# Prompt attention on one Trainium2 core: heads taken in pairs of a small and a large query block

## Chip, cores, metric

The kernel runs on one NeuronCore of one Trainium2 chip. The metric is the device time of one execution in microseconds. It computes everything in float32.

## What is computed

One inference step of a two-layer decoder trunk, for a prompt of 1024 tokens and for 8 samples of one token each, with shared weights. Layer 0 mixes an S5 scan and four mLSTM heads; layer 1 is sparse attention: an indexer scores all keys, keeps the best 256 for each query, and eight heads attend to these. Both layers end in a squared-ReLU MLP. The part that the change touches is the attention of the prompt, cut from the reference:

```python
def dsa_block(q, qi, wi, qpos, ki_all, gather_kv):
    ...
    visible = jnp.arange(s_len)[None, :] <= qpos[:, None]
    score = jnp.where(visible[None], score, -jnp.inf)
    _, idx = lax.top_k(score, topk)
    valid = idx <= qpos[None, :, None]
    k_sel, v_sel = gather_kv(idx)
    qg = q.reshape(bsz, nq, ATT_KV_HEADS, ATT_GROUP, ATT_HEAD_DIM).astype(f32)
    att = jnp.einsum('bqgrd,bqkgd->bqgrk', qg, k_sel.astype(f32)) * (ATT_HEAD_DIM ** -0.5)
    att = jnp.where(valid[:, :, None, None, :], att, -jnp.inf)
    p = jax.nn.softmax(att, axis=-1)
    o = jnp.einsum('bqgrk,bqkgd->bqgrd', p, v_sel.astype(f32))
    return o.reshape(bsz, nq, ATT_WIDTH).astype(q.dtype)
```

A query sees only keys up to its own position. With query blocks of 128 rows, block i (0 to 7) needs i + 1 key blocks of 128.

## The kernel before, in words

The program is a list of phases, one after the other, each a block of instruction streams for the engines with a barrier behind it. The ones around the change are `phase_topk` (it finds the 256 best keys as a mask of 0 and a large negative number in `s.score[i]`, projects queries, keys and values, and turns key and value rows), `phase_attend` (prompt attention), `phase_attend_samples` (sample attention) and the output projection. The kernel gathers nothing for the prompt: it computes the scores of all visible keys and adds the mask.

`phase_attend` works on 64 pieces, each one query block i and one head h; I call such a piece a head, and its place in the order n. The list `heads` (L3000) sets the order, and all three engines walk through it. What is done for a head:

- `scores(n)` (L3025, TensorE): queries times keys into `ps_s[n % 2]`, 128 rows by 128 (i+1) columns, in one or two matmuls.
- `mask(n)` (L3082, VectorE): adds the mask while it copies to `masked[n % 2]` and takes each row's maximum; then a short follow-up (L3085) scales the maximum.
- `exps(n)` (L3123, ScalarE): exponentials in place, with their sum read out behind them (ACTIVATION_READ_ACCUMULATOR).
- `turn_probs(n)` (L3038, TensorE): i + 1 transposes into the PSUM tiles `by_dve` and `by_act`, of which there is one each.
- `copy_t(n)` on VectorE (L3093) and on ScalarE (L3132): half of the turned blocks each, to `probs_t[n % 2]`. With one block VectorE has only a memset (L3094).
- `values(n)` (L3049, TensorE): one product for each key block, summed up in `ps_o`, of which there is one. The trace lists two matmuls for each product.
- `norm(n)` (L3102, L3104, VectorE): reciprocal of the sum and the scaled copy from `ps_o` to `o_tok[n % 2]`.
- `turn(n)` (L3057, TensorE) and `out(n)` (L3138, ScalarE): the transposed result to `m.normed`.

Each engine runs its own queue in the order in which the loops at the end of each stream write it, and waits stand in that queue. `values(n)` waits for both copies of n and for `norm(n-1)` (L3047). `turn_probs(n)` waits for `exps(n)` and for both copies of n-1. `scores(n)` waits for `mask(n-2)` (L3021). The query rows are loaded in `phase_topk` (L2692) in two halves, first the rows of blocks 0 to 3 (semaphore `dma_a`), then those of blocks 4 to 7 (`dma_b`); `scores` waits for the first half at n = 0 and for the second at n = 32 (L3018).

Of the kernel before, what the change touches and what calls it, by code (L numbers as in the profile page):

```python
# [36 lines left out]
TB = T // P  # L37
# [19 lines left out]
AH = 8  # L57
# [2178 lines left out]
def score_width(i):  # L2236

    return P * (i + 1)
# [747 lines left out]
def phase_attend(m):  # L2986
# [10 lines left out]
    ps_o, ps_ot = m.ps[6], m.ps[7]  # L2997
    st = s.stat
    x = m.proj
    heads = [(i, h) for i in range(TB) for h in range(AH)]  # L3000
    n_heads = len(heads)

    def dve_blocks(i):
        return (i + 1) // 2

    with nc.Block() as block:

        @block.sync
        def _(sp):
            sp.wait_ge(m.stored.sem, m.stored.at(6 * 16))  # L3010

        @block.tensor
        def _(pe):
            def scores(n):
                i, h = heads[n]
                if n == 0:
                    pe.wait_ge(m.dma_a.sem, m.dma_a.at(16))
                if n == n_heads // 2:  # L3018
                    pe.wait_ge(m.dma_b.sem, m.dma_b.at(16))
                if n >= 2:  # L3020
                    pe.wait_ge(m.dve_a.sem, m.dve_a.at(n - 1))  # L3021
                w = score_width(i)
                for c in range(0, w, 512):
                    e = min(w, c + 512)
                    last = nc.tensor.matmul(ps_s[n % 2][:, c:e], s.q_rows[:, h, i * P:(i + 1) * P], x[:, KT1 + h // AG, c:e],  # L3025
                                            start=True, stop=True)
                last.then_inc(m.pe_a.sem, 1)

            def turn_probs(n):
                i, h = heads[n]  # L3030
                pe.wait_ge(m.act_a.sem, m.act_a.at(n + 1))
                if n >= 1:
                    pe.wait_ge(m.act_b.sem, m.act_b.at(n))
                    pe.wait_ge(m.dve_b.sem, m.dve_b.at(n))
                half = dve_blocks(i)
                for b in range(i + 1):
                    to, at = (by_dve, b) if b < half else (by_act, b - half)
                    last = nc.tensor.transpose(to[:, at * P:(at + 1) * P], masked[n % 2][:, b * P:(b + 1) * P], m.ident[:])  # L3038
                last.then_inc(m.pe_b.sem, 1)

            def values(n):
                i, h = heads[n]
                g = h // AG
                pe.wait_ge(m.act_b.sem, m.act_b.at(n + 1))
                pe.wait_ge(m.dve_b.sem, m.dve_b.at(n + 1))
                if n >= 1:
                    pe.wait_ge(m.dve_c.sem, m.dve_c.at(n))  # L3047
                for b in range(i + 1):
                    last = nc.tensor.matmul(ps_o[:, 0:DH], probs_t[n % 2][:, b], s.v_tok[:, b, g * DH:(g + 1) * DH],  # L3049
                                            start=(b == 0), stop=(b == i))  # L3050
                last.then_inc(m.pe_c.sem, 1)

            def turn(n):
                pe.wait_ge(m.dve_c.sem, m.dve_c.at(n + 1))
                if n >= 1:
                    pe.wait_ge(m.act_c.sem, m.act_c.at(n))
                nc.tensor.transpose(ps_ot[:, 0:P], o_tok[n % 2], m.ident[:]).then_inc(m.pe_d.sem, 1)  # L3057

            scores(0)
            scores(1)  # L3060
            for n in range(n_heads + 2):
                if n < n_heads:
                    turn_probs(n)
                if n + 2 < n_heads:
                    scores(n + 2)
                if 0 <= n - 1 < n_heads:
                    values(n - 1)
                if n >= 2:
                    turn(n - 2)
# [87 lines left out]
def phase_attend_samples(m):  # L3157
# [93 lines left out]
    for q in m.page_in:  # L3251
# [3 lines left out]
PHASES = [phase_load_x, phase_in0, phase_ml_front, phase_ml_chunks, phase_ml_samples,  # L3255
          lambda m: phase_out(m, "w_out0", 0), lambda m: phase_mlp(m, 0),
          phase_in1, phase_rows, phase_index, phase_topk, phase_attend, phase_attend_samples,
          lambda m: phase_out(m, "w_out1", 1), lambda m: phase_mlp(m, 1), phase_final]

# [45 lines left out]
```

## Time and profile before

| | us |
|---|---|
| median of 3 runs (2888.8 to 2890.6) | 2890.4 |
| profiled execution | 2892.7 |
| its span, first to last instruction | 2890.5 |
| prompt attention, 1786.85 to 1961.86 | 175.0 |

The profile is one execution seen by the hardware profiler. PE is TensorE's matmul pipe, PEld its weight loads, DVE is VectorE, ACT ScalarE, POOL GpSimd, SP SyncE; a q behind a name is that engine's sequencer or queue. A releaser in brackets is what ended an idle time. Matmul durations contain the drain of the array, which overlaps the next matmul; so the time that TensorE needs for a group is read from its start to the start of the next group. The granted clock is given as a share of 2.4 GHz.

### The profile page before, as it was taken

The numbers are of one execution on the slowest core, as the hardware profiler recorded it, in microseconds if no ns is written. First come the engines' busy times: TensorE is split into PE (matmuls) and PEld (weight loads), VectorE is DVE, ScalarE is ACT, GpSimd is POOL, SyncE is SP. The second block draws the span as 40 slices with busy tenths as digits, with TensorE's granted clock in tenths as the row PEclk, the third lists the DMA queues.
The fourth block names the chain that finished last, engine by engine and source line by source line (L and its number), as shares of the span: only waits on it lengthen the run. The fifth ranks groups of instructions, "written<-read, shape, count | busy, mean of one in ns | idle before, by whom it ended". The sixth has DMA issues, their size and how long they took to land. (4 is left out here: it accounts for less than half of the span.)

```text
span 2890.5 us, 42505 instructions
## 1 busy us (share of the span) xinstructions
PE 2696.4 (93%) x16417; PEld 2568.6 (89%) x16417; DVE 1194.2 (41%) x2409; ACT 573.7 (20%) x1043; POOL 969.3 (34%) x420
## 2 busy tenths in 40 slices
PE   8899867899999999999878998998999999999998
PEld 7798756799999999999847997777999999999998
DVE  6959355353112121135358974751453122121223
ACT  3010143212001010011034533540211010010112
POOL 4323301235445344444302311000344444444442
PEclk9999978799999999999978986995899999999998
DMA  6534433311111111111212223003311111111111
GB/s 195 103 78 91 114 95 88 121 44 44 51 44 44 51 44 44 51 44 43 91 29 81 86 69 117 1 1 117 102 39 49 44 51 45 44 51 44 44 51 66
DMA packets 291409, 188.41 MB, mean 65 GB/s; under 512 B 41030, under 2 KB 281290, under 8 KB 290522
## 3 DMA queue, kind: packets, MB, share of 16 engines
q1 hardware_dynamic: 262518, 173.56, 19.9%
q10 hardware_dynamic: 28772, 13.30, 3.0%
q8 instruction: 71, 1.16, 0.2%
q14 instruction: 48, 0.39, 0.0%
HBM read 151.84 MB, written 34.98 MB: 65 GB/s over the span
## 5 line engine op out<-in xcount | busy, mean ns | idle before, releaser
L390 POOL TENSOR_TENSOR w_hi<-w_raw,ones 128x1024 fp32r<-128x1024 f32 x180 | 435.3, 2419 | 1622.8 <-PE ps L399 1481.6
L392 POOL TENSOR_TENSOR w_lo<-w_raw,w_hi 128x1024 fp32r<-128x1024 f32 x180 | 500.9, 2783 | 25.9 <-issue 0.4
L399 PE MATMUL ps<-next_hi,w_hi 128*128 128x344 f32 x1920 | 420.5, 328 | 13.5 <-PEq L1924 9.0
L399 PE MATMUL ps<-out_x_hi,w_hi 128*128 128x344 f32 x1920 | 409.3, 322 | 8.1 <-DVE out_x_lo L1961 8.1
L399 PE MATMUL ps<-next_lo,w_hi 128*128 128x344 f32 x1920 | 413.2, 324 | 0.0
L399 PE MATMUL ps<-next_hi,w_lo 128*128 128x344 f32 x1920 | 410.7, 323 | 0.0
L399 PE MATMUL ps<-out_x_lo,w_hi 128*128 128x344 f32 x1920 | 409.1, 321 | 0.0
L399 PE MATMUL ps<-out_x_hi,w_lo 128*128 128x344 f32 x1920 | 406.9, 320 | 0.0
L1986 DVE TENSOR_TENSOR resid<-ps,resid 128x344 f32 (+1 forms) x240 | 108.8, 509 | 649.1 <-PE ps L399 649.1
L399 PEld LDWEIGHTS ps<-next_hi,w_hi 128*128 128x128 f32 x1920 | 329.5, 192 | 15.3 <-issue 14.3
L399 PEld LDWEIGHTS ps<-out_x_hi,w_hi 128*128 128x128 f32 x1920 | 324.7, 189 | 8.2 <-issue 8.2
L399 PEld LDWEIGHTS ps<-next_lo,w_hi 128*128 128x128 f32 x1920 | 330.7, 192 | 0.0
L399 PEld LDWEIGHTS ps<-out_x_lo,w_hi 128*128 128x128 f32 x1920 | 326.6, 190 | 0.0
L399 PEld LDWEIGHTS ps<-next_hi,w_lo 128*128 128x128 f32 x1920 | 325.5, 191 | 0.0
L399 PEld LDWEIGHTS ps<-out_x_hi,w_lo 128*128 128x128 f32 x1920 | 321.5, 189 | 0.0
L2099 DVE SCALAR_TENSOR_TENSOR relu<-ps,inv_rms 128x344 f32<-128x344 f32 x192 | 87.1, 509 | 510.1 <-PE ps L399 507.9
L2071 ACT ACTIVATE relu<-relu 128x1032 f32<-128x1032 f32 x64 | 68.4, 1069 | 1099.6 <-DVE relu L2099 1099.6
L2090 DVE TENSOR_TENSOR out_x_lo<-relu,out_x_hi 128x1032 f32 (+1 forms) x64 | 119.7, 1870 | 17.1 <-issue 12.9
L399 PE MATMUL ps<-in_x_hi,w_hi 128*128 128x344 f32 x480 | 116.3, 352 | 9.0 <-DVE in_x_lo L433 4.2
L399 PE MATMUL ps<-in_x_lo,w_hi 128*128 128x344 f32 x480 | 104.4, 327 | 0.0
L399 PE MATMUL ps<-in_x_hi,w_lo 128*128 128x344 f32 x480 | 104.0, 326 | 0.0
L399 PEld LDWEIGHTS ps<-in_x_hi,w_hi 128*128 128x128 f32 x480 | 83.1, 197 | 18.3 <-issue 16.0
(541 smaller groups left out, 2901.4 us busy)
## 6 DMA issues: line engine op xcount, KB each, us to landing
w_raw<-in_w_up SPq DMA_DIRECT2D x64, 512.0 KB, 4.0
w_raw<-in_w_down SPq DMA_DIRECT2D x64, 512.0 KB, 4.1
w_raw<-in_w_in SPq DMA_DIRECT2D x36, 512.0 KB, 4.7
resid_spill<-resid SPq DMA_DIRECT2D x2, 4128.0 KB, 14.4
ml_inputs<-in_ring SPq DMA_DIRECT2D x16, 516.0 KB, 3.0
resid<-resid_spill SPq DMA_DIRECT2D x4, 2064.0 KB, 7.3
w_raw<-in_w_out SPq DMA_DIRECT2D x16, 512.0 KB, 4.3
resid<-ml_inputs SPq DMA_DIRECT2D x8, 1024.0 KB, 8.4
```

The source lines that it names most:

```text
L390: m.nc.gpsimd.tensor_tensor(parts(hi), x, one, ALU.mult)
L392: return m.nc.gpsimd.tensor_tensor(parts(lo), x, hi, ALU.subtract)
L399: ins = nc.tensor.matmul(out[c], parts(w), parts(x[:, token_cols(c)]), start=first and n == 0, stop=last and n == 2)
L1986: last = nc.vector.tensor_tensor(x, m.ps[3 * slot + c][:, 0:CH], x, ALU.add)
L2071: nc.scalar.activation(m.relu[slot], m.relu[slot], ACT.Square)
L2090: nc.vector.tensor_tensor(flat(parts(m.h_lo[:, bass.ds(u, 1), :])), m.relu[slot], flat(m.h_hi[:, bass.ds(u, 1), :]), ALU.subtract).then_in ...
L2099: last = nc.vector.scalar_tensor_tensor(m.relu[slot][:, token_cols(c)], m.ps[3 * slot + c][:, 0:CH], 0.0, m.inv_rms[:, token_cols(c)], ALU ...
```

## The change

The order of `heads` changes. Instead of all eight heads of block 0, then those of block 1 and so on to block 7, the list goes through four kinds of pairs: blocks 0 and 7, 1 and 6, 2 and 5, 3 and 4. In each kind, for h = 0 to 7, the head of the small block comes first and then that of the large one. Since the second head is one of block 7, the wait for the second half of the query rows moves from n = 32 to n = 1. Everything else stays, the queues' order in terms of n too.

```diff
-    heads = [(i, h) for i in range(TB) for h in range(AH)]
+    heads = [(i, h) for a in range(TB // 2) for h in range(AH) for i in (a, TB - 1 - a)]
...
                 if n == 0:
                     pe.wait_ge(m.dma_a.sem, m.dma_a.at(16))
-                if n == n_heads // 2:
+                if n == 1:
                     pe.wait_ge(m.dma_b.sem, m.dma_b.at(16))
```

## Rows read from the trace of the kernel before

**Rows 1.** The page's first part: busy time of each engine, share of the span, instructions.
```profile
PE 2696.4 (93%) x16417; PEld 2568.6 (89%) x16417; DVE 1194.2 (41%) x2409; ACT 573.7 (20%) x1043; POOL 969.3 (34%) x420
```

**Rows 2.** Stretches: us, busy us of each engine, granted clock, DMA share, GB/s.
```profile
1786.80:1962.00 175.20, 171.54 (x1120) 138.01 (x1120) 113.78 (x384) 87.76 (x256) 0.00 (x0) 0.98 0.03 8
1786.80:1793.00 6.20, 5.36 (x21) 4.48 (x21) 3.08 (x22) 4.30 (x15) 0.00 (x0) 0.50 0.58 192
1793.00:1800.00 7.00, 5.98 (x37) 4.34 (x37) 5.54 (x34) 4.58 (x22) 0.00 (x0) 0.99 0.00 0
...
1500.00:1505.00 5.00, 2.42 (x15) 1.18 (x14) 3.75 (x4) 2.61 (x6) 0.29 (x1) 1.00 0.15 32
...
1769.00:1783.00 14.00, 11.78 (x59) 9.59 (x57) 1.25 (x5) 6.60 (x20) 0.00 (x0) 0.62 0.01 1
1962.50:2036.00 73.50, 58.76 (x269) 58.03 (x270) 9.34 (x18) 5.43 (x7) 0.00 (x0) 0.51 0.43 133
```

**Rows 3.** Waits in attention: who waited for whom, us in total, times, longest.
```profile
PE ps L3049 <- DVE resid L3104: 0.9, 2, 0.7
```

**Rows 4.** Timeline, largest block: start, duration, engine, line, op, [idle before, releaser].
```profile
1932.89 1.95 PE L3049 MATMUL ps<-keys,resid 128*128 128x128 f32 x16
...
1933.10 1.23 DVE L3082 CUSTOM_DVE_ANT_0 resid<-ps,score 128x1024 f32<-128x1024 f32 x1 [1.03 <-PE ps L3025]
...
1934.40 0.15 DVE L3085 TENSOR_SCALAR small<-small 128x1 f32<-128x1 f32 x1
...
1934.59 1.15 ACT L3123 ACTIVATE resid<-resid,small 128x1024 f32<-128x1024 f32 x1 [2.38 <-DVE small L3085]
1934.68 0.27 PE L3057 MATMUL ps<-ident,resid 128*128 128x128 f32 x1
...
1934.79 1.04 PE L3038 MATMUL ps<-ident,resid 128*128 128x128 f32 x8
...
1935.65 0.19 ACT L3123 ACTIVATION_READ_ACCUMULATOR resid<-resid,small 128x1 f32 x1
1935.66 1.88 PE L3025 MATMUL ps<-proj,hidden 128*128 128x512 f32 x4
...
1937.38 1.95 PE L3049 MATMUL ps<-keys,resid 128*128 128x128 f32 x16
```

**Rows 5.** Timeline, small blocks: two `turn` starts, then mask's follow-up and `norm`.
```profile
1797.34 0.27 PE L3057 MATMUL ps<-ident,resid 128*128 128x128 f32 x1
...
1798.61 0.27 PE L3057 MATMUL ps<-ident,resid 128*128 128x128 f32 x1
...
1798.70 0.15 DVE L3085 TENSOR_SCALAR small<-small 128x1 f32<-128x1 f32 x1
...
1799.05 0.35 DVE L3104 TENSOR_SCALAR resid<-ps,small 128x128 f32<-128x128 f32 x1
```

**Rows 6.** Groups by form in attention: count, busy us, mean ns, idle before.
```profile
L3082 DVE CUSTOM_DVE_ANT_0 resid<-ps,score 128x896 f32<-128x896 f32 x8 | 8.7, 1092 | 7.6 <-PE ps L3025 7.6
...
L3082 DVE CUSTOM_DVE_ANT_0 resid<-ps,score 128x768 f32<-128x768 f32 x8 | 7.7, 958 | 6.1 <-PE ps L3025 6.1
...
L3082 DVE CUSTOM_DVE_ANT_0 resid<-ps,score 128x640 f32<-128x640 f32 x8 | 6.6, 825 | 5.1 <-PE ps L3025 5.1
...
L3132 ACT COPY resid<-ps 128x128 f32<-128x128 f32 x16 | 4.2, 264 | 0.1
```

**Rows 7.** Timeline, end of attention: `norm`, the last `values`, the last two `turn`.
```profile
1958.66 0.35 DVE L3104 TENSOR_SCALAR resid<-ps,small 128x128 f32<-128x128 f32 x1
...
1959.15 2.02 PE L3049 MATMUL ps<-keys,resid 128*128 128x128 f32 x16 [0.66 <-DVE resid L3104]
...
1961.01 0.27 PE L3057 MATMUL ps<-ident,resid 128*128 128x128 f32 x1
...
1961.86 0.33 PE L3057 MATMUL ps<-ident,resid 128*128 128x128 f32 x1 [0.58 <-DVE resid L3104]
```

**Rows 8.** Timeline, start of attention: the first `scores` matmuls.
```profile
1786.85 1.19 PE L3025 MATMUL ps<-proj,hidden 128*128 128x128 f32 x4 [4.43 <-PEq L2658]
```

## Prediction

> **What bounds the kernel now.** TensorE is busy for 93% of the span [rows 1], so I first read what it does while prompt attention runs, from its first scores matmul at 1786.85 [rows 8] to the start of its last `turn` at 1961.86 [rows 7]: 175.0 us. Nothing else runs there, and the next phase begins behind it, so a microsecond more or less in this stage is one more or less at the end. In the table of stretches TensorE counts as nearly always busy there [rows 2], but matmul ends are modelled and overlap, so I go by starts. With eight key blocks (the largest query block) `turn_probs` takes 1935.66 - 1934.79 = 0.87 us, `scores` 1937.38 - 1935.66 = 1.72, `values` 1934.68 - 1932.89 = 1.79 and `turn` 0.11 [rows 4]. Per key block that is 0.109, 0.215 and 0.224, together 0.548. All heads have 8 x (1+2+...+8) = 288 key blocks: 288 x 0.548 + 64 x 0.11 = 164.8 us of TensorE work at full clock. So 10.2 of the 175.0 us are lost, at the start (half clock until 1793 [rows 2]), among the smallest blocks, and some 1.3 at the end. A head of the smallest block takes 1.27 us [rows 5] and has 0.66 of work: there the latency of the chain through the engines decides. A head of the largest has 4.49 of work and takes that: there TensorE decides, and it waited for the `norm` of VectorE in `values` only twice, 0.9 us in all [rows 3].
>
> **What the change does to the work.** It adds and removes no instruction: same 64 heads, same tiles. Order alone changes, and with it which head's work lies between two dependent steps. I write n for the place of a head, s for a small head and b for the large one behind it. The three queues are in program order: TensorE `turn_probs(n)`, `scores(n+2)`, `values(n-1)`, `turn(n-2)`; VectorE `copy_t(n)`, `mask(n+2)`, `norm(n-1)`; ScalarE `copy_t(n)`, `exps(n+2)`, `out(n-2)`.
>
> **The moved wait.** `scores(1)` now needs the second half of the query rows at once. Both loads are issued in the phase before, ahead of the stores of keys and values on the same queue, and from 1769 to 1783 the DMA engines stand at 0.01 [rows 2], so both have landed by 1769, 18 us before attention starts. Cost 0 on both sides: neither wait was ever last.
>
> **The loop that will decide.** `values(n)` waits for `norm(n-1)`, since both use one PSUM tile. On VectorE `norm(n-1)` stands behind `mask(n+2)`, and that waits for `scores(n+2)`. Take n = b. Now `mask(n+2)` is a large mask, `norm(n-1)` belongs to a small head that was ready long before, and the large `values(n)` waits for both. From the start of a large `scores` with w key blocks:
> - `scores` itself 0.215 w; the mask starts 0.21 later (1933.10 - 1932.89) [rows 4];
> - the mask runs 1.225, 1.092, 0.958 or 0.825 us for w = 8, 7, 6, 5 [rows 4, 6], and its small follow-up starts 0.07 behind it (1934.40 - 1933.10 = 1.30) [rows 4];
> - from that follow-up to the end of `norm` 1799.05 + 0.35 - 1798.70 = 0.70 [rows 5];
> - from the end of `norm` to `values` 1959.15 - 1959.01 = 0.14 [rows 7].
> Sum 0.215 w + mask + 1.12: 4.07, 3.72, 3.37 and 3.02 us.
> TensorE alone would be there sooner. Between the large `scores` and the large `values` it has only a small `values`, a `turn`, a small `turn_probs` and a small `scores`: 0.11 + 0.548 x (9 - w). So it arrives at 2.38, 2.71, 3.04 and 3.38 us. The stall is 1.69, 1.01, 0.33 and none; and where `values` starts from a stall it takes 1961.01 - 1959.15 = 1.86 instead of 1.79 [rows 7], 0.07 more. So 1.76, 1.08, 0.40 and 0 us per pair, on 9 x 0.548 + 0.22 = 5.15 us of work: periods of 6.91, 6.23, 5.55 and 5.15. Before, the outermost two heads took 1.27 + 4.49 = 5.76. The large-after-large order hid the same loop, because a large `values`, `turn_probs` and `scores` lay in it.
>
> Of eight pairs of a kind the first falls to the start or to a transition: at the second kind the loop still has 1.30 (mask of w = 7, small work of w = 1 and 2), at the third 0.62. Total 7 x 1.76 + 1.30 + 7 x 1.08 + 0.62 + 7 x 0.40 = 24.6 us.
>
> **The other chain, through ScalarE,** is no longer than this. The large `exps` starts 0.19 behind the mask's follow-up, and its sum is done 1.25 later (1935.65 + 0.19 - 1934.59) [rows 4]: 1.93 + 1.30 + 0.19 + 1.25 = 4.67 after `scores` began. `out` and the small `copy_t`, some 0.26 each by the copy of the same size [rows 6], bring it to about 5.3, while `turn_probs` of that head comes at 4.07 + 1.86 + 0.11 = 6.04. It has 0.7 us to spare and costs nothing, unless the VectorE loop were gone.
>
> **Start and end.** The first `scores` come at 1786.85 at half clock [rows 2, 8]; the second is now 8 blocks wide, so the two take 2 x (0.215 + 1.72) = 3.87 us, to 1790.7. Then mask, exps and the sum 0.21 + 1.30 + 0.19 + 1.25 = 2.95 and the first `copy_t` that waits behind it on ScalarE, 0.3: 1794.0. `turn_probs(1)` 0.87: the first looped `scores(3)` starts at 1794.9, 8.0 us in, with 3.1 us of work done. Lost 4.9. At the end the last head has 5 blocks and the one before it 4. From its `scores` on: 1.08, `values` and `turn` of 4 blocks 1.00, `turn_probs` of 4 blocks 0.44, `values` and `turn` of 5 blocks 1.23, in all 3.75; a wait for ScalarE's copy to about 4.0; `turn_probs` 0.55 and `values` of 4 blocks 0.89, to 5.4. Then the last `values` waits for the `norm` of the head before it, as it does now [rows 7], 0.9, and takes 1.2; the last `norm` takes 0.85 with its gaps, to 8.4 us at the last `turn`, with 6.5 of work in it. Lost 1.9.
>
> **Sum.** 164.7 (to the start of the last `turn`) + 24.6 + 4.9 + 1.9 = 196.1 us against 175.0: +21.1. The span goes from 2890.5 to 2911.6, the profiled execution from 2892.7 to 2913.8. The profiled execution lies 0.1% above the median of the runs, 2890.4, so the forecast for the median is 2890.4 + 21 = 2911.4. Its own range: each stall period rests on gaps read to 0.1 us, 30 of them make +-3; the start may cost up to one period at half clock more, +4.4 (next part); copies and exps could overlap better by 2 at start and end: 2905 to 2919.
>
> [...] The new loop leaves TensorE idle for 1.7 us in every 6.9 (busy 75%). In this trace the clock stayed at 1.00 (2.4 GHz) in 1500 to 1505 although TensorE was busy 2.42 of 5 us there; it rose at 1793 behind 5.36 of 6.2 us busy at 0.50 (1.2 GHz) [rows 2]. So I keep it at full clock. [...]
>
> **Rivals.** (1) The pairing hides the latency, as a mix of short and long work can: `norm` of the small head gets done before TensorE reaches the large `values`. The place is the same wait; the price is the 24.6 us, which falls away, and the point from which it decides is a `norm` end at 2.2 instead of 3.93 us in the outer pairs. Then 164.7 + 4.9 + 1.9 = 171.5, 3.5 us less than now: 2887, or at most 10 less, 2881, if start and end cost nothing either. For it: smallest heads wait most now [rows 5]. Against it: queue order, which puts `norm(n-1)` behind `mask(n+2)`, and the 1.30 us of the mask [rows 4]. (2) The clock falls to 1.2 GHz in the outer pairs. `scores`, `values`, `turn` and `turn_probs` double: 3.44 + 0.21 + 1.30 + 0.70 + 0.14 + 3.65 + 0.22 + 1.74 = 11.4 us a period instead of 6.9, 4.5 each; over eight pairs +36, 2947. The stage behind attention, at 0.51 for 73 us, shows how long it can last [rows 2]; the 1500 to 1505 stretch speaks against it. (3) The order doesn't matter because something of equal length bounds each head, such as the sum of TensorE work: then the gain at the small heads and the start cancel and the time is 2890. TensorE's work is indeed the same; what speaks against it is the stall above.
>
> **How the numbers follow.** Forecast 0.82; (1) 0.08, two thirds of it within 0.2%; (2) 0.06; (3) 0.04. A measurement tells 0.2%, 5.8 us, from no change. Faster: 0.03; same: 0.05 + 0.04 and 0.01 of the forecast's low tail = 0.10; slower: 0.87. The range holds 8 in 10 when it takes the forecast's own range and a little on both sides: 2903 to 2920.
>
> **What would show it.** Right: `values` of large heads wait for VectorE's L3104, some 1.7 us in the outer pairs and 0.3 in the third kind; `turn` starts of every second head 6.9, 6.2, 5.55 and 5.15 us apart; the last `turn` near 1983; clock 1.00 from about 1794. Wrong: a wait in `values` of under 0.5 us in the outer pairs (1), a clock of 0.50 in the stage (2), or waits of `turn_probs` for ScalarE, which would mean that the chain over exps is longer than I read. Most likely to be mis-sized is the start.

## Result and profile after

The changed kernel takes 2908.9 us (median of 6 runs, 2903.8 to 2915.6), the kernel before 2886.7 in the same runs (2879.6 to 2890.6). The ratio is 1.0081 with an interval of 1.0061 to 1.0102: slower by 22 us (the interval is 18 to 29). The profiled execution took 2910.1 us.

The page, with the span and TensorE's busy time, share of the span and count, beside [rows 1]:

```profile
span 2908.4 us, 42504 instructions
...
PE 2698.6 (93%) x16417; PEld 2568.4 (88%) x16417; DVE 1192.7 (41%) x2409; ACT 577.2 (20%) x1043; POOL 968.6 (33%) x420
```

TensorE's busy time is the same to 2 us and its share is again 93%. The page can't show this change: the 20 us hide in gaps of 0.2 to 1.6 us. The stage shows it. Prompt attention now lies between 1781.58 and 1979.65, 198.1 us against 175.0: +23.1. (It starts 5.3 us sooner than in the trace of before, though the code ahead of it is the same. In the traces of this study, that start lies anywhere from 1774.6 to 1786.9. So I compare kernels by the length of the stage, and use whole times only with their intervals.)

The stretches of the stage in the trace of after, with the columns of [rows 2]: the start, its next 2.5 us, the pairs of blocks 0 and 7, of 1 and 6, and of 3 and 4:

```profile
1781.50:1788.00 6.50, 4.20 (x9) 2.08 (x9) 2.30 (x10) 2.80 (x4) 0.00 (x0) 0.74 0.56 184
1788.00:1790.50 2.50, 2.03 (x9) 2.06 (x10) 0.05 (x1) 0.82 (x6) 0.00 (x0) 0.59 0.00 0
...
1800.00:1838.00 38.00, 29.06 (x193) 23.10 (x191) 19.33 (x69) 16.05 (x46) 0.00 (x0) 1.00 0.01 1
1838.00:1895.00 57.00, 49.80 (x328) 39.55 (x327) 31.80 (x110) 25.80 (x73) 0.00 (x0) 1.00 0.00 1
...
1935.00:1981.00 46.00, 43.26 (x299) 35.22 (x297) 29.40 (x99) 21.97 (x66) 0.00 (x0) 1.00 0.01 1
```

In the outer pairs TensorE is busy for 29.06 of 38 us, and the granted clock is 1.00 all the same. In the innermost it waits only at the end. Who waited for whom there, beside [rows 3] (total, times, longest):

```profile
PE ps L3049 <- DVE mark L3094: 10.5, 7, 1.6
PE ps L3049 <- DVE resid L3104: 9.6, 18, 1.1
```

0.9 us in 2 waits have become 20.1 us in 25. One outer period of the changed kernel (start, duration, engine, line, operation, in brackets the idle time before it and its releaser), to be laid beside [rows 4]:

```profile
1797.91 1.88 PE L3025 MATMUL ps<-proj,hidden 128*128 128x512 f32 x4
...
1799.63 0.38 PE L3049 MATMUL ps<-keys,resid 128*128 128x128 f32 x2
...
1799.83 1.22 DVE L3082 CUSTOM_DVE_ANT_0 resid<-ps,score 128x1024 f32<-128x1024 f32 x1 [1.03 <-PE ps L3025]
...
1800.07 0.39 PE L3025 MATMUL ps<-proj,hidden 128*128 128x128 f32 x2
...
1801.13 0.15 DVE L3085 TENSOR_SCALAR small<-small 128x1 f32<-128x1 f32 x1
...
1801.48 0.35 DVE L3104 TENSOR_SCALAR resid<-ps,small 128x128 f32<-128x128 f32 x1
...
1801.78 0.06 DVE L3094 MEMSET mark<- 128x1 f32 x1
...
1801.98 2.02 PE L3049 MATMUL ps<-keys,resid 128*128 128x128 f32 x16 [1.52 <-DVE mark L3094]
...
1803.84 0.27 PE L3057 MATMUL ps<-ident,resid 128*128 128x128 f32 x1
...
1803.95 1.04 PE L3038 MATMUL ps<-ident,resid 128*128 128x128 f32 x8
...
1804.82 0.59 PE L3025 MATMUL ps<-proj,hidden 128*128 128x512 f32 x1
```

This is the loop. The large `scores` start at 1797.91. TensorE then does the small `values`, a `turn`, a small `turn_probs` and the small `scores`, and has nothing more to do at 1800.29. The large mask has started at 1799.83, its follow-up at 1801.13, and only then comes `norm` (L3104, 1801.48), for a head whose `values` was over long before. It ends at 1801.83, and the large `values` starts 0.15 later. Next large `scores`: 1804.82, 6.91 us after the last.

Two things about reading these rows. The bracket says 1.52, the wait was 1.69: the idle time is counted from the modelled end of the last matmul, which lies some 0.16 behind the moment when the next could have started. And the bracket names the memset L3094, which `values` doesn't wait for. It is the next small head's `copy_t` that happens to run last (1801.78) before `values` starts; its own wait is for `norm`, as the code says (L3047). In the second and the third kind of pair, where other work comes last, the same wait carries the right name. The large `values` there:

```profile
1849.56 1.80 PE L3049 MATMUL ps<-keys,resid 128*128 128x128 f32 x14 [0.85 <-DVE resid L3104]
```

```profile
1904.18 1.58 PE L3049 MATMUL ps<-keys,resid 128*128 128x128 f32 x12 [0.17 <-DVE resid L3104]
```

0.85 + 0.16 and 0.17 + 0.16 are the 1.01 and 0.33 of the prediction.

### The profile page after: what moved, and what is told of

Same layout as the page of the kernel before. It is cut to its first block and busy times, and to the rows that moved or that the text cites. A ratio compares the mean times of both kernels' runs of the same rounds, so it can differ in the third digit from the quotient of the medians.

```text
span 2908.4 us, 42504 instructions
## 1 busy us (share of the span) xinstructions
PE 2698.6 (93%) x16417; PEld 2568.4 (88%) x16417; DVE 1192.7 (41%) x2409; ACT 577.2 (20%) x1043; POOL 968.6 (33%) x420
## 5 line engine op out<-in xcount | busy, mean ns | idle before, releaser
L3049 PEld LDWEIGHTS ps<-keys,resid 128*128 128x128 f32 x576 | 71.6, 191 | 39.5 <-issue 37.0
```

## Experiments

The length of attention in each trace, from the first `scores` to the start of the last `turn`, and the periods of the four kinds of pairs, outermost first (the last two periods of a kind differ, since heads of the next kind reach into them):

| kernel | attention, us | periods, us | ratio of whole times |
|---|---|---|---|
| before | 175.0 | | 1 |
| changed | 198.1 | 6.91, 6.23, 5.55, 5.15 | 1.0081 (1.0061 to 1.0102) |
| rising, wait at n = 1 | 175.0 | | 0.9999 (0.9981 to 1.0016) |
| pairs, two tiles for `values` | 178.9 | 5.98, 5.42, 5.15, 5.15 | 1.0019 (1.0006 to 1.0031) |
| pairs, `norm` ahead of `mask` | 207.0 | 6.70, 6.36, 6.12, 5.79 | 1.0103 (1.0079 to 1.0127) |
| four large to one small | 173.0 | | 0.9992 (0.9979 to 1.0005) |
| the same, ends large | 173.0 | | 0.9997 (0.9984 to 1.0010) |
| three large to one small | 179.7 | | 1.0019 (1.0006 to 1.0032) |
| pairs, scaling twice | 212.3 | 7.34, 6.66, 5.99, 5.31 | 1.0120 (1.0100 to 1.0139) |
| rising, scaling twice | 186.4 | | 1.0035 (1.0022 to 1.0048) |

### The wait alone

```diff
-                if n == n_heads // 2:
+                if n == 1:
                     pe.wait_ge(m.dma_b.sem, m.dma_b.at(16))
```

> Rising order as before, but the wait for the second half of the query rows stands at n = 1. Theory (the order costs, the wait is free): within 0.2% of the kernel before, attention 175 us. Rival (the earlier wait costs): slower by whatever the second load is late, with a TensorE wait ahead of the second scores.

Attention took 175.0 us and the ratio is 0.9999. The moved wait costs nothing; all of the effect is the order's.

### The wait for norm taken away

```diff
-    ps_o, ps_ot = m.ps[6], m.ps[7]
+    ps_o, ps_ot = (m.ps[6], m.ps[1]), m.ps[7]
...
-                if n >= 1:
-                    pe.wait_ge(m.dve_c.sem, m.dve_c.at(n))
+                if n >= 2:
+                    pe.wait_ge(m.dve_c.sem, m.dve_c.at(n - 1))
...
-                    last = nc.tensor.matmul(ps_o[:, 0:DH], probs_t[n % 2][:, b], s.v_tok[:, b, g * DH:(g + 1) * DH],
+                    last = nc.tensor.matmul(ps_o[n % 2][:, 0:DH], probs_t[n % 2][:, b], s.v_tok[:, b, g * DH:(g + 1) * DH],
```

`norm` reads the same tile.

> Paired order, but values(n) alternates between two PSUM tiles (bank 6 and bank 1, which the small heads' scores leave free), so it waits for norm(n-2) instead of norm(n-1). Theory (large values stand behind the small norm, which stands behind the large mask): those stalls go; next is ScalarE's chain from the large exps over the small copy to turn_probs, which ends 5.0 us after the large scores began. Periods 5.9, 5.35, 5.15, 5.15 instead of 6.91, 6.23, 5.55, 5.15; attention 198 - 17.6 = about 180 us; ratio to the kernel before about 1.002. Rival (ScalarE's chain or the sum over engines bounds the pairs already): attention stays near 198 us and the ratio at 1.008. Rival (the clock): the same, with a granted clock under 1.

Attention fell from 198.1 to 178.9 us. One outer period of this kernel, where the mask, the large `values`, `norm`, `out`, the small `copy_t`, `turn` and `turn_probs` stand:

```profile
1797.84 1.22 DVE L3082 CUSTOM_DVE_ANT_0 resid<-ps,score 128x1024 f32<-128x1024 f32 x1 [1.03 <-PE ps L3025]
...
1798.30 1.95 PE L3049 MATMUL ps<-keys,resid 128*128 128x128 f32 x16
...
1799.49 0.35 DVE L3104 TENSOR_SCALAR resid<-ps,small 128x128 f32<-128x128 f32 x1
...
1800.48 0.24 ACT L3138 COPY normed<-ps 128x128 f32<-128x128 f32 x1
...
1800.63 0.27 ACT L3132 COPY resid<-ps 128x128 f32<-128x128 f32 x1
...
1800.87 0.30 PE L3057 MATMUL ps<-ident,resid 128*128 128x128 f32 x1 [0.62 <-ACT normed L3138]
...
1801.01 1.05 PE L3038 MATMUL ps<-ident,resid 128*128 128x128 f32 x8
```

`values` (1798.30) no longer waits for `norm` (1799.49); it starts 0.22 after the small `scores`. What is late next is ScalarE: the large `exps` hold up `out` (1800.48) and the small `copy_t` (1800.63, to 1800.90), and TensorE waits at `turn` for that `out` and then starts `turn_probs` at 1801.01. That makes 5.98 us where I expected 5.9, and 5.42 where I expected 5.35; the two inner kinds run at the 5.15 of TensorE's own work. So the loop over `norm` carried 19 of the 23 us, and a second chain lay 0.9 us a pair below it. Even without the loop, pairing doesn't beat the rising order: 178.9 against 175.0.

### Norm ahead of the mask

```diff
-                if n + 2 < n_heads:
-                    mask(n + 2)
                 if n >= 1:
                     norm(n - 1)
+                if n + 2 < n_heads:
+                    mask(n + 2)
```

> Paired order, but VectorE does norm(n-1) ahead of mask(n+2). If only the place of norm behind the mask mattered, the 24.6 us of stalls would go. By my working they don't: norm of the small head must now wait for its values, which TensorE does only behind the large scores (1.72 + 0.22 + 0.2), and takes 0.6, so the large mask starts at 2.8 instead of 1.93, and the chain mask, exps, out, copy_t ends at 6.1 us: outer period 6.1 + 0.87 = 7.0, the next kinds about 6.6, 6.3, 5.95. Attention about 198 + 13 = 211 us, waits move from values (for VectorE) to turn_probs (for ScalarE), ratio 1.013.

The obvious repair makes it worse: 207.0 us. I expected 211, and periods longer by 0.16 to 0.3 than they are. In the trace of this kernel `out`, the small `copy_t`, the `turn` that waits, the large `turn_probs`, the large `scores`, and then reciprocal, `norm` and the large mask:

```profile
1799.21 0.24 ACT L3138 COPY normed<-ps 128x128 f32<-128x128 f32 x1
1799.36 0.27 ACT L3132 COPY resid<-ps 128x128 f32<-128x128 f32 x1
...
1799.60 0.30 PE L3057 MATMUL ps<-ident,resid 128*128 128x128 f32 x1 [0.77 <-DVE resid L3104]
1799.74 1.06 PE L3038 MATMUL ps<-ident,resid 128*128 128x128 f32 x8
...
1800.63 1.88 PE L3025 MATMUL ps<-proj,hidden 128*128 128x512 f32 x4
...
1802.77 0.16 DVE L3102 RECIPROCAL small<-small 128x1 f32<-128x1 f32 x1 [1.25 <-PE ps L3049]
...
1803.01 0.35 DVE L3104 TENSOR_SCALAR resid<-ps,small 128x128 f32<-128x128 f32 x1
1803.28 1.21 DVE L3082 CUSTOM_DVE_ANT_0 resid<-ps,score 128x1024 f32<-128x1024 f32 x1
```

The large mask starts 2.65 us after its `scores` (1800.63 to 1803.28) where it was 1.92 in the changed kernel, because `norm` ahead of it needs the small `values`, and TensorE does those behind the large `scores`. Everything behind the mask, exps, `out` and `copy_t`, moves with it. I had put the wait at `turn_probs`; in the trace it shows one step ahead, at `turn` (1799.60), which waits for the `out` of the large head one place before its own, and that stands behind the large `exps`. (The bracket names L3104, which ended at 1799.46; `out` ended at 1799.45.) But `turn_probs` waits too: it starts 0.14 behind `turn`, which alone takes 0.11, and 0.11 behind the end of the small `copy_t` (1799.63). Both waits are for ScalarE, behind the large `exps`, and end within some 0.03 us of each other. The mask starts 0.27 behind `norm`'s start, before `norm` has ended, which I hadn't counted.

### Small heads that stand alone

```diff
-    heads = [(i, h) for i in range(TB) for h in range(AH)]
+    big = [(i, h) for i in range(2, TB) for h in range(AH)]
+    small = [(i, h) for i in (1, 0) for h in range(AH)]
+    heads = small[-4:]
+    for k in range(12):
+        heads += big[4 * k:4 * k + 4] + small[k:k + 1]
```

The wait for the second half of the query rows stands at the first head of block 4.

> A third order: four heads of block 0 first, then rising blocks 2 to 7 with one small head (blocks 1, then 0) behind every fourth large one. Theory: a small head costs nothing where both neighbours, and the head two behind its successor, are large, since then TensorE has more work between a large scores and the values that waits than the loop needs (4.6 us against 4.07). The latency loss of 12 small heads goes (4 x 0.6 + 8 x 0.3 = 5 us): attention about 170 us, ratio 0.998. Rival (any mix of sizes costs, for instance because each change of size stalls): slower than before by 12 times one outer stall, 1.7 each at most, about 20 us.

TensorE's line in this kernel around one head of block 0 among heads of block 7 (large `scores`, small `values`, large `turn_probs`, large `scores`, large `values`):

```profile
1942.06 1.88 PE L3029 MATMUL ps<-proj,hidden 128*128 128x512 f32 x4
1943.78 0.38 PE L3053 MATMUL ps<-keys,resid 128*128 128x128 f32 x2
...
1944.11 1.04 PE L3042 MATMUL ps<-ident,resid 128*128 128x128 f32 x8
1944.98 1.88 PE L3029 MATMUL ps<-proj,hidden 128*128 128x512 f32 x4
1946.70 1.95 PE L3053 MATMUL ps<-keys,resid 128*128 128x128 f32 x16
```

No row has a bracket: there is no idle time. Between the large `scores` at 1942.06 and the large `values` at 1946.70 lie 4.64 us, against the 4.07 that the loop needs. Taking TensorE's work from the distance between `turn` starts, no head behind the seventh loses more than 0.04 us until the end, apart from two of block 2 with 0.23 and 0.32. A mix of sizes as such costs nothing here; what costs is too little work between a large `scores` and the `values` behind it. The gain was 2.0 us in the stage and not the 5 that I expected: the small heads lose 5 us in the rising order, but 2.2 of it in the first four, which I left as they were, and 0.8 came back at the end, where the last head was a small one. A ratio of 0.9992 can't be told from 1.

Moving that last small head to the front:

```diff
-    heads = small[-4:]
+    heads = small[-5:]
     for k in range(12):
-        heads += big[4 * k:4 * k + 4] + small[k:k + 1]
+        heads += big[4 * k:4 * k + 4] + small[k:k + 1][:k < 11]
```

> Four large heads to one small as in the earlier run, but the small head at the very end moved to the start (five heads of block 0 first), so that the last values and norms have large work beside them. Theory: the end loses 1.7 instead of 2.4 us; attention about 172.5 us, ratio 0.999, at the edge of what can be told from 1.

It gave back at the front what it gained at the end: 173.0 again, ratio 0.9997. Neither order is shown to beat the kernel before.

### Small heads that stand too close

```diff
-    heads = small[-4:]
+    heads = small[-4:] + big[:12]
     for k in range(12):
-        heads += big[4 * k:4 * k + 4] + small[k:k + 1]
+        heads += big[12 + 3 * k:15 + 3 * k] + small[k:k + 1]
```

> Four heads of block 0, the eight of block 2, four of block 3, then one small head behind every third large one. By the loop, the values of a large head between two small ones at distance 1 and 3 has only a small values, a small scores and a large turn_probs to hide the mask and norm in: it stalls 0.4 to 0.6 us where blocks 3 to 6 are mixed with block 1, 0.7 to 0.9 where block 7 is mixed with block 0, 11 times, 7.4 us in all, against none with four large heads between. Attention about 173 + 7 = 180 us, ratio 1.002. Rival (small heads that stand alone are free whatever the distance): 173 us, ratio 0.999.

179.7 us, expected 180. The waits come 11 times, at the first large head behind each small one, from 0.25 to 0.77 by the brackets. One among blocks 7 and 0:

```profile
1936.14 2.02 PE L3053 MATMUL ps<-keys,resid 128*128 128x128 f32 x16 [0.77 <-DVE resid L3108]
```

0.77 + 0.16 = 0.93; the loop gives 4.07 - (1.72 + 0.22 + 0.11 + 0.87 + 0.22) = 0.93. One large head less between two small ones, and each of the 11 costs a wait of 0.41 to 0.93 us. For the row shown the loop and the trace agree to the hundredth of a microsecond.

### A dearer norm

```diff
+                V.tensor_scalar(o_tok[n % 2], ps_o[:, 0:DH], st[:, a + 3:a + 4], None, ALU.mult)
+                V.drain()
                 V.tensor_scalar(o_tok[n % 2], ps_o[:, 0:DH], st[:, a + 3:a + 4], None, ALU.mult).then_inc(m.dve_c.sem, 1)
```

The result is the same; the scaling is done again.

> Paired order with the scaling of norm done twice in a row (about 0.43 us more on VectorE between the mask and values). Theory (mask, then norm, then values is the loop): every period of the three outer kinds grows by the whole 0.43, to 7.34, 6.66 and 5.98, the innermost only by 0.14 to 5.29, since there 0.36 of it is hidden; attention 198 + 11 = 209 us, ratio near 1.013. Rival (ScalarE's chain bounds the pairs): 0.7 us of room in the outer kind, so no growth there.

7.34, 6.66, 5.99 and 5.31 against 7.34, 6.66, 5.98 and 5.29: the added 0.43 appears in full where the loop binds, and only its part beyond 0.36 where it doesn't. Attention took 212.3 us where I expected 209; 1.65 of the difference is one outer period of 8.99 us, to which I come below.

> Rising order, as before, with the same second scaling. Theory: for blocks 3 to 7 nothing changes (2.30 to 4.49 us a head), because TensorE comes to values later than norm by more than 0.43; blocks 0 and 1, where VectorE has about 1.1 and 1.5 us of work in 1.25 and 1.5, grow by 0.3 and 0.4 a head; with 0.9 at the end 6 us in all, ratio 1.002. Rival (any work added to VectorE costs in full): 64 x 0.43 = 27 us, ratio 1.010.

For blocks 3 to 7 nothing changed (2.33 against 2.30, then 2.85 to 4.49 as before) until the last heads, as expected. But the stage grew by 11.4 us and not by 6. I had left out block 2, which went from 1.75 to 2.11 a head (2.0 us in all): there VectorE's own work, with the longer `norm`, is some 1.9 us a head, more than TensorE's. The end lost 1.7 more and not 0.9. And the heads of block 0 came to 1.97 instead of the 1.55 expected, 4.5 us for the block where I expected 2.4. That isn't the price of the scaling alone, since TensorE ran at 1.2 GHz through most of that block (columns of [rows 2]):

```profile
1787.30:1798.20 10.90, 9.85 (x35) 7.74 (x35) 7.30 (x38) 5.38 (x24) 0.00 (x0) 0.50 0.00 0
```

The granted clock rose at 1798.3, 17 us after attention began; in the kernel before it rose 6.3 us after. No run here separates the two causes, or shows why the clock stayed low for so long in this one. Whichever it is, work added to VectorE didn't cost in full: 11.4 us against the rival's 27.

### How far the clock is

Scaling twice brought something else. In the outer pairs of that kernel one period took 8.99 us instead of 7.34. Its stretches of 3 us (columns of [rows 2]):

```profile
1815.00:1818.00 3.00, 1.05 (x8) 0.77 (x7) 2.42 (x9) 1.19 (x3) 0.00 (x0) 1.00 0.00 0
1818.00:1821.00 3.00, 3.00 (x19) 3.00 (x20) 0.46 (x3) 0.93 (x6) 0.00 (x0) 0.68 0.00 0
1821.00:1824.00 3.00, 3.00 (x12) 2.15 (x11) 1.25 (x3) 0.68 (x2) 0.00 (x0) 0.75 0.00 0
1824.00:1827.00 3.00, 1.05 (x8) 0.78 (x7) 2.42 (x9) 1.19 (x3) 0.00 (x0) 1.00 0.00 0
```

The granted clock fell from 2.4 to 1.2 GHz for some 3 us, behind a wait of 2.1. So I made the waits longer: the scaling three times, and five times.

> Paired order with the scaling of norm done three times (2 x 0.43 = 0.86 us more than in the changed kernel). Theory, with the clock at 1.00: periods 7.77, 7.09, 6.41 and 5.72, attention 198 + 25 = 223 us. With the scaling done twice the granted clock fell to 0.50 once for some 3 us, behind a stall of 2.1 us in a period of 7.34, and cost 1.6 us. Rival of the prediction (the waits of the pairs bring the clock down): with longer stalls this should come in most of the outer periods, each up to 4.5 us longer, attention up to 250 us; theory without it: never or once again.

Of this kernel and the next one there is one execution each, beside one of the kernel before on the same chip: 2943.7 and 3006.4 us against 2892.1. The three-fold kernel, its outer pairs and the next kind:

```profile
1796.00:1846.00 50.00, 37.07 (x209) 29.90 (x207) 27.58 (x90) 16.12 (x45) 0.00 (x0) 0.90 0.00 1
1846.00:1903.00 57.00, 43.62 (x283) 34.48 (x283) 38.07 (x128) 23.02 (x65) 0.00 (x0) 1.00 0.00 1
```

> Paired order with the scaling of norm done five times (4 x 0.43 = 1.72 us more). Theory, with the clock at 1.00: periods 8.63, 7.95, 7.27 and 6.58, TensorE at work for 60 to 78% of them; attention about 198 + 52 = 250 us. Rival (the waits bring the clock down): a granted clock well under 1.00 over the outer kinds and periods of up to 13 us there, attention 270 to 290 us.

The five-fold kernel, its four kinds of pairs:

```profile
1796.00:1871.00 75.00, 52.10 (x254) 41.81 (x255) 44.07 (x147) 20.79 (x59) 0.00 (x0) 0.82 0.00 1
1871.00:1935.00 64.00, 46.17 (x243) 36.74 (x241) 42.71 (x138) 20.07 (x56) 0.00 (x0) 0.87 0.00 1
1935.00:1990.00 55.00, 41.27 (x241) 31.86 (x242) 40.04 (x131) 18.98 (x52) 0.00 (x0) 0.94 0.00 1
1990.00:2035.00 45.00, 33.12 (x207) 24.46 (x205) 35.82 (x118) 17.05 (x48) 0.00 (x0) 1.00 0.00 1
```

Attention took 231.5 and 294.4 us, where full clock would have given 223 and 250 by the loop. With the scaling three times the clock fell, among the pairs, in the outer ones alone, to 0.90 on average, in three falls that cost 1.65 us each; five times brought it to 0.82, 0.87, 0.94 and 1.00. But not all of the excess is the clock's. In the innermost pairs of the five-fold kernel the clock was at 1.00, and yet a period took 7.47 us and not 6.58; in the third kind it took 7.89 and not 7.27, also where the clock was full. There the small `values` waits as well, for the lengthened `norm` of the large head ahead of it, which my loop of one wait a pair leaves out:

```profile
2005.15 0.91 PE L3049 MATMUL ps<-keys,resid 128*128 128x128 f32 x6 [0.65 <-DVE resid L3107]
```

In the changed kernel, with the single scaling, the granted clock was 1.00 from 1792 to the end of the stage. The rival of the clock was wrong for this change, but by a small margin, as far as one trace of each kernel tells: a wait of 1.7 us in a period of 6.9 didn't touch the clock, one of 2.1 in 7.34 did once in eight pairs, one of 2.6 in 7.77 in three of eight, and the waits of 3.3 in the five-fold kernel did in seven of eight (the eighth wait was 2.9).

The Trainium skill ("TensorE: Matmul & The Clock Gate", section "HAM oscillation — how this bites in real kernels") describes a kernel whose bursts of matmuls are parted by waits of 3 to 5 us for DMA, and whose clock falls again at each of them. The trace of the five-fold kernel agrees, with a fall at each of seven waits of 3.3 us. The one fall at a wait of 2.1 us shows that shorter waits can do it too here.

## Why the prediction was right

- **Where it is decided.** Only attention changed, and TensorE's own work (164.8 us in each order) was right: the pairs with no stall run at 5.15 us.
- **The moved wait** costs nothing, as worked out; shown by the run with the wait alone.
- **The loop over mask and norm.** Stalls of 1.69, 1.01, 0.33 and 0 us were forecast; the trace has 1.52, 0.85 and 0.17 by the brackets, each with 0.16 to add, and none. All four periods are as forecast to 0.01, and the stalls of all pairs add up to 24.4 us (23 brackets with 0.23 added to each) against 24.6. Taking the wait away removed 19 us, lengthening it by 0.43 lengthened the periods by 0.43: the cause is shown.
- **The chain through ScalarE.** Said to have 0.7 us to spare and to matter only if the VectorE loop were gone. With the loop gone it did, with 5.98 us a period, so 0.93 below the loop. The spare time was a little more than I said because the chain is shorter: in the outer period shown, the small `copy_t` ends 4.97 us after the large `scores` began, and not at 5.3.
- **Start and end.** These terms were mis-sized, as the prediction said of the start. The first three rows on TensorE (first two `scores`, the first large `turn_probs`, the first looped `scores`):

```profile
1781.58 3.87 PE L3025 MATMUL ps<-proj,hidden 128*128 128x128 f32 x6 [4.43 <-PEq L2658]
...
1788.47 1.94 PE L3038 MATMUL ps<-ident,resid 128*128 128x128 f32 x8 [2.69 <-ACT resid L3132]
1790.20 2.72 PE L3025 MATMUL ps<-proj,hidden 128*128 128x512 f32 x4
```

`turn_probs(1)` starts 6.89 us in, 0.26 sooner than I said. But the clock, back at 1.00 during the long wait, was at 0.59 from 1788 to 1790.5. `turn_probs` took 1.73 instead of 0.87, and the `scores` at 1790.20 took until 1792.76, 2.56 instead of 1.72, both while the granted clock was at 0.50, from 1788.5 to 1791.9. The next large `scores` came at 1797.91, 7.71 behind. That is 1.4 us more than forecast for the start. At the end I counted 8.4 us from the last `scores` to the last `turn`, and it is 9.1, because the last but two `values` already waits for a `norm`. Together 2.1: 196.1 was forecast and 198.1 measured, +21.1 and +23.1.
- **The clock.** It stayed at 1.00 in the pairs, as forecast, but the ground for it was thin: one stretch of 5 us in which TensorE was busy for 2.42 us. That stretch couldn't have told that a wait of 0.43 us more would bring the first fall. This part of the forecast came out with some luck.
- **The forecast** of +21 us (2911.4 against a before of 2890.4) stands beside +22 in the medians, 2908.9 against 2886.7. With an interval of 18 to 29 us the whole times can't tell 21 from 23, so that they meet to 1 us is chance. The stage is the better test.
- **Rival 1** (small heads hide latency) is right in itself, but not for pairs: with four large heads to one small, the stage was 2.0 us shorter (in the whole time that can't be told from nothing). Its decisive point was the right one, `norm` ending before TensorE arrives. **Rival 3** falls with it: equal TensorE work gave times from 173 to 207 us, by order and queue alone.

## What to carry to other kernels

In a pipeline of in-order queues with one output tile, ask of each wait what stands ahead of the awaited instruction on its own engine, then count the work that the waiting engine has in between. Equal work in an order that pairs short with long leaves little between two long pieces, and then the long piece's latency shows. A small piece is free only if the pieces around it, as far as the pipeline looks ahead, are large; and before swapping two instructions in a queue, check what the one put ahead itself waits for.

## What the runs showed of the hardware that I had not expected

- The granted clock fell to 1.2 GHz within pairs when TensorE waited 2.1 us of 7.34 (once in eight pairs of one trace), and not at 1.7 of 6.91. One such fall lengthened a period by 1.65 us.
- At the start of attention TensorE waited 2.7 us behind a large `scores`, and the clock was at 1.2 GHz again for most of the next 2.5 us (0.59 on average).
- With the rising order and the scaling twice, the granted clock stayed at 0.50 for the first 17 us of attention, although TensorE was listed as busy for 9.85 of 10.9 us of it; in the kernel before it was back at 1.00 after 6.3 us. Why isn't shown.
- VectorE began the next mask 0.27 us after the start of a `norm` whose listed duration is 0.35: the listed durations overlap by some 0.08, and TensorE's by 0.16. A loop is best worked out from the differences of starts.
